# Loading the first input in other places and spreading its norms over the first feature tiles, in an eight-core diffusion layer

**Trace summary.** The page is one execution under the profiler, slowest core; times in us unless marked ns, Lnnn a source line. Parts: engine busy times, 40 slices in busy tenths (PEclk is TensorE's granted clock), DMA queues, the critical chain, the costliest instruction groups (busy, mean ns, idle before and its releaser), DMA issues.

```text
span 1199.9 us, 23865 instructions; the slowest of 8 cores (1190.6 to 1199.9 us)
## 1 busy us (share of the span) xinstructions
PE 1026.9 (86%) x8750; PEld 617.3 (51%) x8750; DVE 584.7 (49%) x1150; ACT 528.2 (44%) x920; POOL 115.9 (10%) x260
## 2 busy tenths in 40 slices
PE   1477999999999898677879788887979799999997
PEld 0234555554654554345547465554646455665546
DVE  4224211211233787545868587676858465222114
ACT  3245111111234888565657475665748115211112
POOL 2000001000001000012112030211202000100000
PEclk9987999999999999878999799889979999999999
DMA  9960849952114610053250513415041974798002
GB/s 165 175 151 1 139 89 156 161 97 47 46 61 73 106 37 1 1 78 55 47 95 18 94 36 75 77 34 98 13 79 28 168 184 78 140 170 156 1 1 105
DMA packets 31888, 100.03 MB, mean 83 GB/s; under 512 B 5984, under 2 KB 15808, under 8 KB 24224
## 3 DMA queue, kind: packets, MB, share of 16 engines
q0 software_dynamic: 15840, 79.90, 39.4%
q1 hardware_dynamic: 15936, 18.62, 4.9%
HBM read 168.56 MB, written 9.44 MB: 148 GB/s over the span
## 4 chain that ended last, share of the span: by engine, by line
PE 65%; DVE 10%; ACT 9%; issue 8%; DMA 6%; DVEq 0%; SPq 0%; ACTq 0%; POOL 0%; POOLq 0%
PE ps L431 24%; PE ps L452 13%; PE ps L621 9%; DMA t_xT<-xT 3%; DMA t_ring<-w_ada 2%; PE ps L410 2%; PE ps L509 2%; PE ps L826 2%; ACT t_xT L1104 1%; DVE t_scr L1362 1%; PE ps L687 1%; PE ps L872 1%; PE ps L697 1%; PE ps L705 1%; DVE t_xT L1438 1%
## 5 line engine op out<-in xcount | busy, mean ns | idle before, releaser
L431 PE MATMUL ps<-t_uF,t_ring 128*128 128x256 bf16 (+1 forms) x1408 | 241.4, 333 | 8.4 <-DMA t_ring<-w_gu 5.1
L431 PEld LDWEIGHTS ps<-t_uF,t_ring 128*128 128x128 bf16 x1408 | 139.9, 100 | 108.2 <-issue 17.0
L1259 DVE TENSOR_TENSOR t_arena<-t_scrb,ps 128x512 bf16<-128x512 bf16 (+1 forms) x110 | 63.8, 581 | 262.6 <-PE ps L431 232.7
L621 PE MATMUL ps<-t_uF,t_ring 128*128 128x384 bf16 x736 | 153.6, 358 | 31.8 <-ACT t_arena L1050 25.9
L935 ACT ACTIVATE t_scrb<-ps 128x512 bf16<-128x512 f32 (+1 forms) x110 | 56.0, 512 | 235.0 <-PE ps L431 234.9
L452 PE MATMUL ps<-t_arena 128*128 128x512 bf16 (+1 forms) x682 | 120.2, 334 | 0.0
L891 ACT ACTIVATE t_scrb<-t_xT 128x512 bf16<-128x512 f32 (+1 forms) x80 | 42.5, 541 | 172.4 <-DVE t_xT L1227 150.6
L621 PEld LDWEIGHTS ps<-t_uF,t_ring 128*128 128x128 bf16 x736 | 71.8, 105 | 84.7 <-issue 54.1
L1104 ACT ACTIVATE t_xT<-ps 128x384 bf16<-128x384 f32 (+2 forms) x264 | 97.0, 470 | 40.2 <-PE ps L697 32.0
L1227 DVE SCALAR_TENSOR_TENSOR t_xT<-ps,t_modx,t_xT 128x512 f32<-128x512 f32 (+1 forms) x56 | 35.6, 636 | 131.1 <-PE ps L452 120.7
L452 PEld LDWEIGHTS ps<-t_arena 128*128 128x128 bf16 x682 | 66.7, 98 | 50.2
(11 more groups left out here) (229 smaller groups left out, 1500.3 us busy)
## 6 DMA issues: line engine op xcount, KB each, us to landing
t_ring<-w_gu POOLq DMA_DIRECT2D x22, 1024.0 KB, 12.4
t_ring<-w_ada POOLq DMA_DIRECT2D x17, 1024.0 KB, 13.6
t_arena<-w_down POOLq DMA_DIRECT2D x13, 704.0 KB, 16.2
t_ring<-w_cxab POOLq DMA_DIRECT2D x8, 1024.0 KB, 16.8
t_ring<-w_qkv POOLq DMA_DIRECT2D x6, 1024.0 KB, 9.8
t_xT<-xT SPq DMA_DIRECT2D x16, 256.0 KB, 12.7
t_ring<-w_zg POOLq DMA_DIRECT2D x8, 512.0 KB, 6.7
x_s<-t_xT SPq DMA_DIRECT2D x8, 384.0 KB, 2.3
```

The source lines that it names most:

```text
L431: i = e.matmul(ps[:, m * 512:m * 512 + WIDE[seg]], lhsT=r[:, o:o + 128], rhs=u_of(c, seg), start=(c == 0), stop=(c == 7))
L621: m_ = e.matmul(b[:, 0:384], lhsT=r[:, part * 1024 + c * 128:part * 1024 + (c + 1) * 128], rhs=uF[:, c, cols], start=(c == 0), stop=(c == 7))
L1259: e.tensor_tensor(out=hTs[l][:, ft, SPAN[seg]], in0=scrb[ft % 2][:, SPAN[seg]], in1=gu_pair(l, n)[:, 512:512 + WIDE[seg]], op=ALU.mult).th ...
```

**Old kernel.**

| | before |
|---|---|
| time, median of 3 runs | 1198.71 us (1198.39 to 1199.27) |
| the profiled execution: its own time | 1201.45 us |
| its span on the slowest core | 1199.9 us (cores: 1190.6 to 1199.9) |
| TensorE matmul busy | 1026.9 us (86%) |
| VectorE busy | 584.7 us (49%) |
| ScalarE busy | 528.2 us (44%) |
| chain that ended last: TensorE / VectorE / ScalarE / DMA | 65% / 10% / 9% / 6% |
| granted TensorE clock, mean of the core | 0.945 |

**Computes.**

```python
m  = silu(cond) @ ada_w + ada_b                      # 9 vectors: shift, scale, gate, three times
zt = x_sample + grid_pos_embed                       # latent tokens only
x  = x + 0.5 * gate1 * swiglu(rmsnorm(x) * (1 + scale1) + shift1)
# swiglu(u) = (silu(u @ wg) * (u @ wu)) @ wd,  D_MODEL = 1024, D_FF = 2816
u  = rmsnorm(x) * (1 + scale2) + shift2
x  = x + gate2 * mixer(u)                            # short conv and bidirectional gated DeltaNet
x  = x + 0.5 * gate3 * swiglu(rmsnorm(x) * (1 + scale3) + shift3)
y  = rmsnorm(x)
```

**Modification.** The x of p is sent when the first gate chunk has landed, that of o when the third has, each as two transfers of four j instead of eight of one. The order of the units becomes s0 to s5, p0 to p5, s6, s7, p6, p7, o0 to o7, then each tile for s, p and o as before. The squares of every norm go into u's own columns (free at that time) instead of two shared buffers, so they no longer wait for the matmul two tiles back. The norms of p and o of the first half-step are cut into pieces between units, and their shift is shared between ScalarE (even j) and VectorE (odd j), by way of the f32 buffer `xn` that s uses. The p sums stand after the fourth unit (s3), the o sums after the tenth (p3).

```diff
--- before.py
+++ after.py
@@ -23,11 +23,12 @@
 RING = 4
 MERGE = (1, 2, 4, 8, 16, 32, 64)
 COUNTS = {}
-ALONE = 6
 SPAN = {"p": slice(0, 256), "s": slice(256, 768), "o": slice(768, 1280)}
 WIDE = {"p": 256, "s": 512, "o": 512}
 SEGS = ("spo", "sp")
-UNITS = [[(seg, ft) for seg in SEGS[l] for ft in range(n)] + [(seg, ft) for ft in range(n, NFT) for seg in SEGS[l]] for l, n in ((0, ALONE), (1, 3))]
+UNITS = [[("s", ft) for ft in range(6)] + [("p", ft) for ft in range(6)] + [("s", 6), ("s", 7), ("p", 6), ("p", 7)] + [("o", ft) for ft in range(8)]
+         + [(seg, ft) for ft in range(8, NFT) for seg in SEGS[0]],
+         [(seg, ft) for seg in SEGS[1] for ft in range(3)] + [(seg, ft) for ft in range(3, NFT) for seg in SEGS[1]]]
 
 
 class Sig:
@@ -281,7 +282,7 @@
 
         ld_c = [sig(f"const_in{i}") for i in range(6)]
         ld_dn = [sig(f"down_in{i}") for i in range(8)]
-        ld_x = {seg: [sig(f"x_in_{seg}{i}") for i in range(8)] for seg in "spo"}
+        ld_x = {"s": [sig(f"x_in_s{i}") for i in range(8)], **{seg: [half for half in (sig(f"x_in_{seg}0"), sig(f"x_in_{seg}1")) for _ in range(4)] for seg in "po"}}
         w_in_slot = [sig(f"weights_in_slot{i}") for i in range(RING)]
         ld_s0 = [sig(f"state_in{i}") for i in range(2)]
         st_state = [[sig(f"state_out{d}_{i}") for i in range(2)] for d in range(2)]
@@ -400,8 +401,7 @@
                     q.wait_ge(*rln.at((k, "s")))
                 if j == 0 and k == 1 and seg == "p":
                     q.wait_ge(*mod_done.at(9))
-                c = SPAN[seg]
-                e.matmul(sum_bank(k, seg)[:, 0:WIDE[seg]], lhsT=onesb, rhs=scrb[j % 2][:, c], start=(j == 0), stop=(j == 7)).then_inc(*nmm.up((k, j, seg)))
+                e.matmul(sum_bank(k, seg)[:, 0:WIDE[seg]], lhsT=onesb, rhs=u_of(j, seg), start=(j == 0), stop=(j == 7)).then_inc(*nmm.up((k, j, seg)))
 
             def span_mm(ps, lhs, rhs, n):
 
@@ -426,7 +426,7 @@
                 for m in range(2):
                     for c in range(8):
                         if ft == 0 and m == 0:
-                            q.wait_ge(*(u_odd if l == 0 and seg == "s" and c % 2 else u_done).at((2 * l, c, seg)))
+                            q.wait_ge(*(u_odd if l == 0 and c % 2 else u_done).at((2 * l, c, seg)))
                         o = (m * 8 + c) * 256 + (ft % 2) * 128
                         i = e.matmul(ps[:, m * 512:m * 512 + WIDE[seg]], lhsT=r[:, o:o + 128], rhs=u_of(c, seg), start=(c == 0), stop=(c == 7))
                     i.then_inc(*(u_mm if m else g_mm).up((l, ft, seg)))
@@ -474,10 +474,10 @@
             q.wait_ge(*mod_done.at(0))
             for n in range(len(UNITS[0])):
                 gu_unit(0, n)
-                if n == ALONE - 2:
+                if n == 3:
                     for j in range(NT):
                         norm_sum(0, "p", j)
-                elif n == 2 * ALONE - 2:
+                elif n == 9:
                     for j in range(NT):
                         norm_sum(0, "o", j)
                 f2, last = divmod(UNITS[0][n][1], 2)
@@ -886,9 +886,7 @@
             def square(k, seg, j):
                 c = SPAN[seg]
                 q.wait_ge(*(x_pos.at((j, seg)) if k == 0 and seg != "p" else ld_x[seg][j].at(0) if k == 0 else xup.at((k - 1, j, seg))))
-                if j >= 2:
-                    q.wait_ge(*nmm.at((k, j - 2, seg)))
-                e.activation(out=scrb[j % 2][:, c], in_=xT[:, j, c], func=AF.Square).then_inc(*nsq.up((k, j, seg)))
+                e.activation(out=u_of(j, seg), in_=xT[:, j, c], func=AF.Square).then_inc(*nsq.up((k, j, seg)))
 
             def rstd_of(k, seg):
                 c = SPAN[seg]
@@ -921,11 +919,12 @@
                     for j in range(NT):
                         apply(k, segs[-1], j)
 
-            def apply_first():
+            def apply_first(seg, js):
+                w = cond_of(seg)
                 q.wait_ge(*modx_done.at((0, 0)))
-                for j in range(0, NT, 2):
-                    q.wait_ge(*na.at((0, j, "s")))
-                    e.activation(out=uF[:, j, SPAN["s"]], in_=xn[:, j, :], func=AF.Identity, scale=modx[:, j, 0:1], bias=mod[:, j, 0:1]).then_inc(*u_done.up((0, j, "s")))
+                for j in js:
+                    q.wait_ge(*na.at((0, j, seg)))
+                    e.activation(out=u_of(j, seg), in_=xn[:, j, 0:WIDE[seg]], func=AF.Identity, scale=modx[:, j, w:w + 1], bias=mod[:, j, w:w + 1]).then_inc(*u_done.up((0, j, seg)))
 
             def gate(l, n):
                 seg, ft = UNITS[l][n]
@@ -945,23 +944,23 @@
             for j in range(NT):
                 square(0, "s", j)
             rstd_of(0, "s")
-            apply_first()
+            apply_first("s", range(0, NT, 2))
             for n in range(len(UNITS[0])):
                 gate(0, n)
-                if n == ALONE - 3:
+                if n == 2:
                     for j in range(NT):
                         square(0, "p", j)
+                elif n == 3:
                     rstd_of(0, "p")
-                elif n == ALONE - 1:
-                    for j in range(NT):
-                        apply(0, "p", j)
-                elif n == 2 * ALONE - 3:
-                    for j in range(NT):
-                        square(0, "o", j)
-                    rstd_of(0, "o")
-                elif n == 2 * ALONE - 1:
-                    for j in range(NT):
-                        apply(0, "o", j)
+                elif n == 4:
+                    apply_first("p", range(0, NT, 2))
+                elif 6 <= n < 10:
+                    square(0, "o", 2 * n - 12)
+                    square(0, "o", 2 * n - 11)
+                    if n == 9:
+                        rstd_of(0, "o")
+                elif 11 <= n < 15:
+                    apply_first("o", (2 * n - 22,))
             q.wait_ge(*hm.at((0, NFT - 1, "o")))
             norm(1, SEGS[0])
 
@@ -1310,26 +1309,35 @@
                 for k in range(2):
                     e.tensor_tensor(out=w_all[:, :, :, k], in0=PT[:, w0 + 2 * n * k:w0 + 2 * n * k + n].unsqueeze(2).to_broadcast([128, n, 11]),
                                     in1=Fb.unsqueeze(1).to_broadcast([128, n, 11]), op=ALU.mult).then_inc(*const.up("edges"))
-            q.wait_ge(*rs.at((0, "s")))
-            for j in range(NT):
-                e.tensor_tensor(out=xn[:, j, :], in0=xT[:, j, SPAN["s"]], in1=rstd[:, SPAN["s"]], op=ALU.mult).then_inc(*na.up((0, j, "s")))
+            def scale_first(seg, js):
+                q.wait_ge(*rs.at((0, seg)))
+                for j in js:
+                    if seg != "s":
+                        q.wait_ge(*(u_odd if j % 2 else u_done).at((0, j, "s" if seg == "p" else "p")))
+                    e.tensor_tensor(out=xn[:, j, 0:WIDE[seg]], in0=xT[:, j, SPAN[seg]], in1=rstd[:, SPAN[seg]], op=ALU.mult).then_inc(*na.up((0, j, seg)))
+
+            def apply_first(seg, js):
+                w = cond_of(seg)
+                for j in js:
+                    q.wait_ge(*na.at((0, j, seg)))
+                    e.tensor_scalar(out=u_of(j, seg), in0=xn[:, j, 0:WIDE[seg]], scalar1=modx[:, j, w:w + 1], scalar2=mod[:, j, w:w + 1], op0=ALU.mult, op1=ALU.add).then_inc(*u_odd.up((0, j, seg)))
+
+            scale_first("s", range(NT))
             ada(0, 4)
             derive_scale(0, 72)
             q.wait_ge(*modx_done.at((0, 0)))
-            for j in range(1, NT, 2):
-                q.wait_ge(*na.at((0, j, "s")))
-                e.tensor_scalar(out=uF[:, j, SPAN["s"]], in0=xn[:, j, :], scalar1=modx[:, j, 0:1], scalar2=mod[:, j, 0:1], op0=ALU.mult, op1=ALU.add).then_inc(*u_odd.up((0, j, "s")))
+            apply_first("s", range(1, NT, 2))
             for n in range(len(UNITS[0])):
                 up(0, n)
-                if n == ALONE - 2:
-                    for j in range(NT):
-                        normed(0, "p", j)
-                elif n == 2 * ALONE - 4:
-                    for j in range(NT):
-                        place_rows(j, "o")
-                elif n == 2 * ALONE - 2:
-                    for j in range(NT):
-                        normed(0, "o", j)
+                if n == 3:
+                    scale_first("p", range(NT))
+                    apply_first("p", range(1, NT, 2))
+                elif 5 <= n < 9:
+                    place_rows(2 * n - 10, "o")
+                    place_rows(2 * n - 9, "o")
+                elif 10 <= n < 14:
+                    scale_first("o", (2 * n - 20, 2 * n - 19))
+                    apply_first("o", (2 * n - 19,))
                 seg, ft = UNITS[0][n]
                 if seg == "p" and ft % 2 == 0 and 10 <= ft <= 20:
                     ada(ft // 2 - 1, ft // 2)
@@ -1656,9 +1664,8 @@
 
             def load_down(l, j):
                 if l == 0:
-                    q.wait_ge(*u_done.at((0, 6, "s")))
-                    q.wait_ge(*u_odd.at((0, 7, "s")))
-                    q.wait_ge(*x_pos.at((7, "o")))
+                    q.wait_ge(*u_done.at((0, 6, "o")))
```

(12 more changed lines are left out.)

**After the run.** Run time went down by 1.4%.

The changed kernel takes 1181.67 us (median of 4 runs, 1179.95 to 1183.73) against 1198.57 us before: a ratio of 0.9859, 95% interval 0.9842 to 0.9876, so 16.9 us less. In some executions of a kernel, never of the changed one, the cores of one die ran at a lower granted clock and took some per cent longer; every time, ratio and median here is of the others. The profiled execution took 1183.73 us, with a span of 1182.2 us on its slowest core (cores: 1170.3 to 1182.2).

A forecast was written before the change was run, and what follows sets the result against it. TensorE was taken to bound the first half-step's gate and up projections; first gate chunk 0.5, gaps 7.4 and slow matmuls 9.5 sum to about 17 us saved, giving 1182 us, range 1175 to 1191.

The forecast's parts named there:

- The excess of the stage: First half-step's gate and up projections: about 30.4 us excess, 14.2 us waits for ScalarE and 16.2 us matmuls at lower clock.
- an earlier first gate chunk: Start of the stage: the chunk no longer shares the DMA engines with p, about 0 to 1 us, summed as 0.5.
- The other half's part (o) goes whole: TensorE's 4.8 us wait in front of o should go almost whole, covered by ten units from p4 on.
- The prompt's part (p) gains little: The 2.6 us in front of p goes almost whole; TensorE waits about 7 us at the p sums, against 6.8 us before.
- The landing of p's x: Arrival of p's input: 70 to 73 us, against 74.5 us before, issued later but without o behind it.
- Why p is late: DMA of p's x: it lands when the weights ahead of it are through, at 74.5 us before the change.
- Nothing is given back later: Stages after this one should only shift; the first weight chunk behind the ring has six o units (21 us) to land.
- The other side: p's x near 80 us, TensorE waits 15 us, clock falls, o squares hold it: 1202 us; chance of slower 0.03.

**Why the prediction was right.**

The forecast was 1182 us (1175 to 1191), and the kernel took 1181.67 us. The main cause of the 16.9 us is that the norms of the prompt's (p) and the other half's (o) tokens no longer stop TensorE, but for one wait: they run in pieces beside units that need nothing of them. With the new transfers of x and the squares in u's columns, but with the old order of units and the norms in blocks, the kernel still took 1196.3 us.

- **The excess of the stage.** The prediction compared ten feature tiles with two later gapless ones and found 30.4 us of excess in 119.7 us: 14.2 us of waits and 16.2 us of matmuls at a lower clock. That both would shrink was right. In the changed kernel the stage is 17.1 us earlier at its end: 5.9 us from waits, 10.8 us from slow matmuls and 0.4 us from an earlier first gate chunk, against 7.4, 9.5 and 0.5 us in the forecast. That the sum fits to within 1 us is in part luck: the waits gave 1.5 us less than forecast and the slow matmuls 1.3 us more. Nor is all of the 16.2 us a matter of the norms: 1.4 us of it lies in the first s units, ahead of every norm of p and o, and the changed kernel still has it (1.7 us).
- **The other half's part (o) goes whole.** Right, and it is most of the gain: from the o sums on, the excess went from 14.2 us (6.2 us of waits, 8.0 us of slow matmuls) to 0.1 us. Before, its sums, the p unit between and its first units ran at clocks of 0.72 and 0.50 between 97 and 118 us, with waits of 0.35 to 3.55 us; after, the clock is 1.00 there and TensorE never waits. The prediction counted ten units from p4 on as cover for o; they are six (p4, p5, s6, s7, p6, p7, 13.9 us), and six were enough. Three ingredients share in it: with the norm of o in blocks under the new order the kernel took 1186.7 us and the stage ended 5.7 us later, with the pieces but the old order of units 1191.9 us and 9.3 us later, with the squares in two shared buffers 1185.2 us and 4.5 us later. By their ratios to the kernel before, only the old order is clear of the changed kernel's interval; for the other two it is the profile that shows the loss.
- **The prompt's part (p) gains little.** It gained 2.8 us, but not by the steps that were given. The wait ahead of the p sums was put at about 7 us, "against 6.8 us before"; but the 6.8 us before were 5.5 us at the p sums and 1.4 us at the o sums, and the wait after was 8.35 us. So p's waits did not fall (8.0 us before with those of its first units, 8.35 us after), and all of the 5.9 us came from o. What p gained is 3.1 us of slow matmuls. The landing of p's x, put at 70 to 73 us, was the step most off: its first half landed at 73.2 us and the whole at 74.5 us, 1.1 us earlier than before (75.6 us; the 74.5 us that the prediction started from is the fifth of eight tiles). The sums stand one unit earlier than before, at 65.5 us instead of 69.0 us, so their wait grew.
- **Why p is late.** The prediction said that the weights ahead of it share the DMA engines. Shown: between 50 and 63 us, before o's x was sent, the queue of x had 7.0% of the engines' time and moved 0.20 MB of p's 1.05 MB, and the queue of weights had 93.4%. With everything from the third gate chunk on held back until p had landed, p's second half took 7.7 us instead of 24.3 us to land, p's wait vanished, and the kernel took 1177.0 us. The prediction also counted on p without o behind it. That did not come about: o's x waits for the third gate chunk, was sent at 62.7 us, and ran beside p's last 10 us. Between 63.1 and 73.2 us the queue of x moved 1.59 MB, of which at most 0.85 MB were p's. How much earlier p would land with o alone held back stays open; no run tests it.
- **Nothing is given back later.** Right: from the stage's end to the end of the span it is 1029.9 us before and 1029.2 us after.
- **The other side.** Slower (1202 us) would have needed p's x near 80 us and ScalarE or VectorE holding the short p units. VectorE does hold them when given a block (3.4 us before p6 in the kernel with block norms), and when it waits for a late x of o (2.9 us, with the gate chunks held back). In the changed kernel a p unit of 1.7 us carries two position sums (1.3 us) and a product (0.4 us) on VectorE, and two squares (1.2 us) and a Silu (0.4 us) on ScalarE, which just fits.

**What to carry to other kernels.**

Before hiding a small serial stage behind matmuls, list its chain (squares, sums, rstd, scales, shifts) and give each link enough independent units: pieces without cover, cover without pieces, and pieces tied together by a two-buffer ping-pong each ended this stage 4.5 to 9.3 us later. Price a gap with the matmuls behind it: here the waits fell by 5.9 us and the slow matmuls by 10.8 us. A small transfer that the next stage needs should not be sent beside a long run of queued weights; if they are held back for it, look for what then comes late in their stead.

**What the runs showed of the hardware.**

A transfer of short rows got a small share of the DMA engines beside queued weights of long rows. In the changed kernel, 50 to 66 us, the DMA queues (packets, MB, share of 16 engines; q0 carries the weights, q1 the x):

```profile
q0 software_dynamic: 370, 2.49, 91.8%
q1 hardware_dynamic: 274, 0.28, 7.7%
```

Both moved a like number of packets, 370 and 274, but those of x hold 1.0 KB and those of the weights 6.7 KB (MB by packets), so x got 7.7% of the engines' time. The Trainium skill, "DMA: Bandwidth & Descriptors", section "Queues, rings and completion order", says that each DMA engine takes turns between the queue rows it has work for, a packet at a time. Equal turns would give equal counts; 370 and 274 are near that, though no run shows that the profile's packets are the page's.

The clock did not follow the length of a single wait alone. With the norm of o in blocks, one wait of 3.35 us behind 9 us of matmuls without a gap left the granted clock at 1.00. With the third and fourth gate chunks held back until p's x had landed, one of 2.47 us left it at 1.00 as well, but one of 2.85 us, behind 12 us of matmuls without a gap, was followed by 0.76 on average from 85 to 92 us. With the old order, one of 3.23 us followed by three of 0.8 us with one to three matmuls between them left it at 0.52 and 0.56 for 11 us. Behind the 8.35 us wait of the changed kernel it was 0.50 from 74 to 80 us. The Trainium skill, "TensorE: Matmul & The Clock Gate", Part 1, says that the clock is halved by default and that activity releases it; the trace agrees in that the matmuls behind the 8.35 us wait and those among the scattered waits ran at the lower level (0.50 and 0.52), and the busy stretch from 93 to 108 us at the upper (1.00).
